# MoE output rows weighted at eviction and summed in DRAM by an accumulating indirect DMA, on one Trainium2 core

## Chip, cores and metric

The kernel runs on one core of a Trainium2 chip (trn2). The metric is the device time of one execution in microseconds; of several runs the median counts. The engines are TensorE (PE), VectorE (DVE), ScalarE (ACT), GpSimd (POOL) and SyncE (SP); 16 DMA engines move data for the queues of SP, ACT and POOL.

## What is computed

One encoder layer on two requests of 256 tokens, 512 tokens of 1,024 channels in float32. Attention, an mLSTM mixer and the projections come first and are not touched. Then comes the mixture of experts: each token is routed to 2 of 16 experts and receives the weighted sum of both.

```python
out = jnp.zeros_like(t)
for e in range(N_EXPERTS):
    he = jax.nn.silu(t @ w_gate[e]) * (t @ w_up[e])
    out = out + dense_w[:, e:e + 1] * (he @ w_down[e])
...
x = x + g2 * hier_moe(h2, ...)
```

`dense_w` has two entries other than zero in a row. A final RMS norm with a gain gives the output.

## The kernel before

The kernel is written engine by engine, with semaphores between the engines and no scheduler; the order of the instructions on each engine is the order of the code.

*Routing.* VectorE computes for each token its two experts, two weights (`topw`), and for both a tile (`tile_of`) and a place in it (`place_of`). A tile is 128 slots of one expert, filled from place 0 in the order of the tokens. Each expert has one tile at least, so there are 16 tiles or more in pairs; in these runs there are 16, which hold 1,024 token rows in 2,048 slots. From one-hot products (`hot_place`, `hot_tile`) TensorE builds `ids`: for each place and tile the token, 0 for an empty slot. `pos` is the way back: for each token its two row numbers in the tiles.

*Expert loop.* For each tile `s` GpSimd gathers the 128 token rows named by `ids` from `h2_rows` in DRAM into `xs` (two buffers, in turn), by an indirect DMA; `fetch(s, q)` waits until the rows of tile `s - 2` have been transposed (`xT_full`), copies one column of `ids` to `ids_now`, and issues the gather. SP loads the weights, 6 MB a tile. TensorE transposes the rows (`turn_x`), ScalarE and VectorE split them and every weight half into a high and a low part (`half_high` and `xsT_high` on ScalarE, `moe_low` and `xsT_low` on VectorE), and TensorE multiplies: gate and up of tile `s`, then down of tile `s - 1`. `he` is transposed and split too (`heT_high` on ScalarE, `heT_low` on VectorE). At the end of a step, `last_row` evicts the finished 1,024-column output row block of the tile before from PSUM to `ybuf` (the trace calls it `inout`, as it does `xs`): ScalarE the first 512 columns, VectorE the others. ScalarE then waits for VectorE's half and stores the block to `y_rows` in DRAM:

```python
act.activation(ybuf[:, q, 0:COLS], psum[:, 5, :], ACT.Copy).then_inc(y_act, 1)
act.wait_ge(y_act, s)
act.wait_ge(y_dve, s)
act.dma_start(y_rows[bass.ds((s + -1) * P, P), :], ybuf[:, q, :]).then_inc(y_stored[q], 16)
```

ScalarE's next instruction behind it is `heT_high`, for which `heT_low` on VectorE waits.

*Tail.* When the last block is stored, GpSimd issues eight gathers by `pos`: for each of four tiles of tokens two, into `pair`. ScalarE weights the first of the two, VectorE adds the second with its weight, multiplies by `g2`, adds to `x`, and normalises one tile behind; ScalarE stores the four outputs at the end.

*Zeros.* Early, beside the projections, SP stores 4 MB of zeros to the rows of `y_rows` that may never be written.

Of the kernel before, what the change touches and what calls it, by code (L numbers as in the profile page):

```python
# [35 lines left out]
P = 128  # L36
# [136 lines left out]
def list_groups():  # L173

    g = [("cT", "v"), ("gainT", "v"), ("ada0", "v"), ("ada1", "v"), ("modT0", "v"), ("ada2", "v"),
         ("modT1", "v"), ("ada3", "v"), ("modT2", "v"), ("modT3", "v")]
    g += [(f"xT{k}", "s") for k in range(KD)]
    for kind, what in STEPS:
        g += {"piece": lambda: finished_by(*what), "swap": lambda: [(f"swap{what}", "v")],
              "turn": lambda: [(f"modT{what}", "v")], "gateT": lambda: [("gateT", "s")],  # L180
              "values": lambda: [("av", "s")]}[kind]()
    for b in range(TT):
        bg = [(f"bg{4 * b + n}", "s") for n in range(4)]
        g += [(f"score{b}.{j}", "v") for j in range(PAIRS)]
# [15 lines left out]
    g += [("ids", "v")]  # L200
    return g
# [18 lines left out]
def hybrid_layer(nc, x_prompt, x_sample, c_prompt, c_sample, ada_w, ada_b, norm1_g, w_in, conv_w,  # L220
# [4 lines left out]
    with ctx:  # L225
# [61 lines left out]
        y_rows = nc.dram_tensor("y_rows", [2 * MAX_PAIRS * P, D], F32, kind="Internal").ap()  # L287
# [7 lines left out]
        def const(name):  # L295
# [57 lines left out]
        pair = ([mqkf[:, n * D:(n + 1) * D] for n in range(4)]  # L353
                + [slot3[:, n * D:(n + 1) * D] for n in range(4)])
        ids = placed_over("ids", "mvb", 0, [P, 2 * MAX_PAIRS], U32)
        pos = sb("pos", [P, TT, 2], U32)
# [6 lines left out]
        hot_tile = [route[:, 256 + n * 24:280 + n * 24] for n in range(2 * TT)]  # L363

# [65 lines left out]
        rows_stored = sem("rows_stored")  # L430
# [15 lines left out]
        pair_landed = [sem(f"pair_landed{i}") for i in range(2 * TT)]  # L446
        first_ready = sem("first_ready")
# [65 lines left out]
        def load_last_pair(eng):  # L513

            eng.wait_ge(tiles_ready, 1)
            return eng.value_load(tile_expert[0:1, 2 * MAX_PAIRS:2 * MAX_PAIRS + 1],
                                  min_val=MIN_PAIRS - 1, max_val=MAX_PAIRS - 1)

# [23 lines left out]
        def _(sp):  # L542
# [48 lines left out]
            for piece in PIECES[16:]:  # L591
                old = before_in_ring(piece)
                if old in SPLITS:
                    sp.wait_ge(low_ready, SPLITS.index(old) + 1)
                elif old is not None:
                    wait_used(sp, old)
                elif piece in ADA_PIECES:
                    wait_full(sp, f"xT{KD - 1}")
                load_piece(piece)
                if piece == ("aq", 3):  # L600

                    sp.wait_ge(zeros_ready, 1)
                    sp.dma_start(y_rows[2 * MIN_PAIRS * P:2 * MAX_PAIRS * P, :]
                                 .rearrange("(s p) d -> p s d", p=P),
                                 og[:, 0:2, :].rearrange("p a b -> p (a b)").rearrange("p (s d) -> p s d", s=1)
                                 .to_broadcast([P, 2 * (MAX_PAIRS - MIN_PAIRS), D])).then_inc(zeros_stored, 16)
# [44 lines left out]
            load_down(e, 1)  # L651


        @block.tensor
        def _(pe):
# [362 lines left out]
            def tile_step(s, q, fills, before):  # L1018
# [11 lines left out]
                if before:  # L1030
                    pe.wait_ge(y_act, s + -1)
                    pe.wait_ge(y_dve, s + -1)
# [20 lines left out]
            pe.wait_ge(y_act, last_pair * 2 + 1)  # L1053
            pe.wait_ge(y_dve, last_pair * 2 + 1)
# [13 lines left out]
        def _(act):  # L1068
# [303 lines left out]
            act.wait_ge(y_stored[1], last_pair * 16)  # L1372
            act.activation(ybuf[:, 1, 0:COLS], psum[:, 5, :], ACT.Copy).then_inc(y_act, 1)
            act.wait_ge(y_act, last_pair * 2 + 2)
            act.wait_ge(y_dve, last_pair * 2 + 2)
            act.dma_start(y_rows[bass.ds((last_pair * 2 + 1) * P, P), :], ybuf[:, 1, :]).then_inc(y_stored[1], 16)
            act.wait_ge(y_stored[0], last_pair * 16 + 16)
            act.wait_ge(y_stored[1], last_pair * 16 + 16)
            act.activation(small[:, 56:57], eps[:, :], ACT.Copy).then_inc(rows_stored, 1)


            def weight_first(t):
                act.wait_ge(pair_landed[2 * t], 16)
                act.activation(pair[2 * t], pair[2 * t], ACT.Copy, scale=topw[:, t, 0:1]).then_inc(first_ready, 1)

            weight_first(0)
            weight_first(1)
            for t in range(TT):
# [4 lines left out]
                if t + 2 < TT:  # L1393
                    weight_first(t + 2)
            for t in range(TT):
                act.wait_ge(y_ready, t + 1)
                r, tt = t // TPR, t % TPR
                act.dma_start(y_out[r][0, tt * P:(tt + 1) * P, :], xbuf[:, t, :]).then_inc(out_stored, 16)
# [4 lines left out]
        def _(dve):  # L1403
# [478 lines left out]
            for n in range(2):  # L1882
# [4 lines left out]
            link(dve.scalar_tensor_tensor(out=pos[:, :, :], in0=tile_of, scalar=float(P), in1=place_of,  # L1887
                                          op0=ALU.mult, op1=ALU.add))
# [9 lines left out]
            emptied(dve.tensor_copy(ids[:, :], bank("ids", 2 * MAX_PAIRS)))  # L1898
# [38 lines left out]
            low_half(0, 0, GATE, 0)  # L1937
            low_half(1, 1, GATE, 1)
# [40 lines left out]
            dve.wait_ge(y_stored[1], last_pair * 16)  # L1979
            dve.tensor_copy(ybuf[:, 1, COLS:D], psum[:, 6, :]).then_inc(y_dve, 1)  # L1980
# [23 lines left out]
        def _(pool):  # L2004
# [56 lines left out]

            def gather(q, idx):
                pool.indirect_dma_start(xs[:, q, :], None, h2_rows,
                                        bass.IndirectOffsetOnAxis(ap=idx, axis=0)).then_inc(xs_landed[q], 16)
# [4 lines left out]
            gather(1, ids[:, 1:2])  # L2069
            def fetch(s, q):  # L2070
# [13 lines left out]
            pool.wait_ge(rows_stored, 1)  # L2084
            for t in range(TT):
                for n in range(2):
                    pool.indirect_dma_start(pair[2 * t + n], None, y_rows,
                                            bass.IndirectOffsetOnAxis(ap=pos[:, t, n:n + 1], axis=0)
                                            ).then_inc(pair_landed[2 * t + n], 16)


def shape_constants():
# [40 lines left out]
    put(LATE, late, "tokid", i[:, None] + P * np.arange(TT)[None, :])  # L2133
# [22 lines left out]
```

## Time and profile before

| | us |
|---|---|
| median of 3 runs | 897.73 |
| lowest and highest | 895.46, 900.43 |
| the profiled execution | 894.43 |
| its span | 892.6 |

The profile is of one execution. A group line gives the busy time, the count and the mean of one kind of instruction; a timeline line gives its start in the span, its duration, and in brackets the idle time of the engine just before it and what ended that. Numbers in the names of buffers are left out. The landing of a DMA counts from the beginning of its issue. Matmul ends are modelled.

### The profile page before, as it was taken

To read this page: it belongs to the slowest core of one execution; us is meant where nothing else is said; L and a number is where in the kernel's file an instruction comes from. 1 tells how busy PE (TensorE), PEld (TensorE's weight loads), DVE (VectorE), ACT (ScalarE), POOL (GpSimd) and SP (SyncE) were. 2 spreads that over 40 slices of the span, in tenths; PEclk is the share of its full clock that TensorE was granted. 3 is DMA by queue.
4 is the path that set the end of the run, shared out by engine and by line. 5 is a ranking of instruction groups with operands and counts; after the bars stand their busy time and mean duration, and the time that the engine had idled before them with its cause. 6 is when DMAs were issued, how large, how long until landed. Compare 5 with 4: busy or idle time off the path is not lost.

```text
span 892.6 us, 10120 instructions
## 1 busy us (share of the span) xinstructions
PE 773.3 (87%) x3811; PEld 615.6 (69%) x3811; DVE 537.4 (60%) x670; ACT 391.6 (44%) x454; POOL 232.0 (26%) x123
## 2 busy tenths in 40 slices
PE   4598999969999999988799755899999999999920
PEld 2376777747788888767578734788888877888710
DVE  1355544340446454496703666788888888888827
ACT  1442222312324334242321423677677776777514
POOL 0253333323122232224923102123222332220030
PEclk9599999989799999999999666999999999999975
DMA  9787565537112121142310872799999999997343
GB/s 329 254 241 233 163 180 177 172 129 218 47 48 72 48 64 51 52 151 75 94 48 1 350 332 72 262 379 411 385 396 390 407 400 378 386 394 280 117 173 157
DMA packets 74976, 189.99 MB, mean 213 GB/s; under 512 B 12946, under 2 KB 43770, under 8 KB 68796
## 3 DMA queue, kind: packets, MB, share of 16 engines
q1 hardware_dynamic: 66336, 160.51, 49.8%
q0 software_dynamic: 4848, 17.59, 5.7%
q10 hardware_dynamic: 3756, 11.41, 3.2%
q8 instruction: 24, 0.39, 0.2%
q14 instruction: 12, 0.10, 0.0%
HBM read 172.71 MB, written 16.78 MB: 212 GB/s over the span
## 4 chain that ended last, share of the span: by engine, by line
PE 54%; DVE 22%; issue 13%; ACT 4%; DMA 4%; ACTq 1%; POOL 0%; SPq 0%; POOLq 0%; DVEq 0%
PE psum L666 39%; DVE moe_low L1905 11%; ACT half_high L1287 2%; DMA xbuf<-x_sample 2%; PE psum L719 2%; PE psum L737 2%; PE psum L896 2%; PE psum L834 1%; PE psum L658 1%; PE psum L876 1%; PE psum L759 1%; DVE slot L1518 1%; PE psum L855 1%; PE psum L846 1%; DVE xsT_low L1914 1%
## 5 line engine op out<-in xcount | busy, mean ns | idle before, releaser
L2020 POOL TENSOR_TENSOR low_ring<-front_ring,high_ring 128x1024 fp32r<-128x1024 f32 x54 | 131.4, 2435 | 320.5 <-ACT high_ring L1116 320.5
L1116 ACT ACTIVATE high_ring<-front_ring 128x1024 fp32r<-128x1024 f32 x54 | 57.1, 1058 | 233.7 <-PE psum L666 201.1
L666 PE MATMUL psum<-h_low,high_ring 128*128 128x512 f32 x312 | 118.2, 396 | 0.0
L666 PE MATMUL psum<-h_high,high_ring 128*128 128x512 f32 x312 | 116.9, 391 | 0.0
L666 PE MATMUL psum<-h_high,low_ring 128*128 128x512 f32 x280 | 114.4, 408 | 1.1 <-POOL h_low L2028 0.5
L1905 DVE TENSOR_TENSOR moe_low<-front_ring,half_high 128x2048 fp32r<-128x2048 f32 x48 | 107.9, 2285 | 10.3 <-ACT half_high L1287 10.3
L666 PE MATMUL psum<-half_high,xsT_low 128*128 128x512 f32 x256 | 103.2, 403 | 10.4 <-DVE xsT_low L1914 6.3
L666 PE MATMUL psum<-moe_low,xsT_high 128*128 128x512 f32 x256 | 101.2, 395 | 0.0
L666 PE MATMUL psum<-half_high,xsT_high 128*128 128x512 f32 x256 | 101.1, 395 | 0.0
L1287 ACT ACTIVATE half_high<-front_ring 128x2048 fp32r<-128x2048 f32 x48 | 91.1, 1915 | 8.4 <-PE psum L666 8.4
L1905 DVE TENSOR_TENSOR moe_low<-slots,half_high 128x2048 fp32r<-128x2048 f32 x32 | 73.1, 2286 | 13.1 <-ACT half_high L1287 13.1
L2074 POOL COPY ids_now<-ids 128x1 uint32 x14 | 25.8, 1844 | 172.2 <-PE psum L981 172.2
L666 PEld LDWEIGHTS psum<-h_low,high_ring 128*128 128x128 f32 x312 | 59.8, 192 | 11.9
L666 PEld LDWEIGHTS psum<-h_high,high_ring 128*128 128x128 f32 x312 | 58.9, 189 | 12.9 <-issue 0.2
L666 PEld LDWEIGHTS psum<-h_high,low_ring 128*128 128x128 f32 x280 | 53.0, 189 | 19.1 <-issue 5.2
L666 PEld LDWEIGHTS psum<-half_high,xsT_low 128*128 128x128 f32 x256 | 48.8, 191 | 23.4 <-issue 13.2
L1287 ACT ACTIVATE half_high<-slots 128x2048 fp32r<-128x2048 f32 x32 | 60.4, 1912 | 6.7 <-PE psum L666 6.7
L666 PEld LDWEIGHTS psum<-half_high,xsT_high 128*128 128x128 f32 x256 | 48.7, 190 | 10.9
L666 PEld LDWEIGHTS psum<-moe_low,xsT_high 128*128 128x128 f32 x256 | 48.9, 191 | 10.1
L666 PE MATMUL psum<-half_high,heT_low 128*128 128x512 f32 x128 | 51.6, 403 | 2.7 <-DVE heT_low L1926 2.7
L666 PE MATMUL psum<-half_high,heT_high 128*128 128x512 f32 x128 | 50.4, 394 | 0.0
L666 PE MATMUL psum<-moe_low,heT_high 128*128 128x512 f32 x128 | 50.4, 394 | 0.0
(269 smaller groups left out, 1325.7 us busy)
## 6 DMA issues: line engine op xcount, KB each, us to landing
front_ring<-w_down SPq DMA_DIRECT2D x16, 2048.0 KB, 11.4
front_ring<-w_in SPq DMA_DIRECT2D x34, 512.0 KB, 5.3
xbuf<-ada_w SPq DMA_DIRECT2D x32, 512.0 KB, 4.2
slot<-w_gate SPq DMA_DIRECT2D x8, 2048.0 KB, 10.1
slots<-w_up SPq DMA_DIRECT2D x8, 2048.0 KB, 9.9
slots<-w_gate SPq DMA_DIRECT2D x8, 2048.0 KB, 10.1
front_ring<-w_up SPq DMA_DIRECT2D x8, 2048.0 KB, 9.8
y_rows<-inout ACTq DMA_DIRECT2D x16, 512.0 KB, 11.2
```

Source lines behind the costliest of these rows:

```text
L658: mm = pe.matmul(out, lhs(k), rhs(k), start=(k == 0), stop=(k == count - 1))
L666: mm = pe.matmul(out, lhs(a, k), rhs(b, k), start=(start and k == 0 and a == 1), stop=(stop and k == count - 1 and (a, b) == (0, 0)))
L719: mm = pe.transpose(out[:, n, :], s, ident)
L737: mm = pe.matmul(bank(name)[g * QUAD:(g + 1) * QUAD, own], cT[:, 2 * j + n, :], w[:, n, own], start=(j == 0), stop=(j == 3))
L759: pe.matmul(bank(name), const("one").to_broadcast([P, P]), modrow[:, n % 2, :], start=True, stop=True).then_inc(psum_full, 1)
L834: mm = pe.matmul(bank(name)[:, (h % 2) * SEQ:(h % 2 + 1) * SEQ], rot[at:at + A_HD, 1 + j, b * P:(b + 1) * P], rot[at:at + A_HD, 0, r * SEQ ...
L896: mm = pe.matmul(bank(f"pv{b}")[:, h * 64:(h + 1) * 64], pTb[:, 2 * h + s, :], av[:, r * TPR + s, kv * 64:(kv + 1) * 64], start=(s == 0), ...
L1116: act.activation(dst, src.rearrange("p (k n) -> p k n", k=KD), ACT.Copy).then_inc(high_ready, 1)
L1287: act.activation(half_high[place], half_of(slot, h), ACT.Copy).then_inc(half_split, 1)
L1905: dve.tensor_tensor(low_of(slot, h), half_of(slot, h), half_high[place].bitcast(F32), ALU.subtract).then_inc(low_dve, 1)
L2020: pool.tensor_tensor(low, src, high.bitcast(F32), ALU.subtract).then_inc(low_ready, 1)
L2074: pool.tensor_copy(ids_now[:, q:q + 1], ids[:, bass.ds(s, 1)])
```

## The change

- The rows are weighted when they are evicted: ScalarE's and VectorE's halves are multiplied by a weight per slot, `w_now[:, q]`. The weights per slot come from one more one-hot product (`slot_w`), eight small VectorE products and eight matmuls behind `ids`. GpSimd copies one column of `slot_w` per tile.
- ScalarE's store to `y_rows` goes. GpSimd adds the block to `y_sum` (512 token rows in DRAM, zeroed early) by an indirect DMA with `compute_op=add`, whose destination rows are the tile's `ids`. It waits for each such DMA to land before it goes on, as two tiles can hold the same token.
- Empty slots have the id 1,024 and not 0; with `bounds_check` both the gather and the addition skip them. `xs` is cleared once.
- The eight gathers, `pos`, ScalarE's weighting and VectorE's first addition in the tail go. SP loads the four tiles of `y_sum`, and stores two of the four outputs. The zero store shrinks from 4 MB to 2 MB.

```diff
@@ tensor
+            name = "slot_w"
+            wait_bank(pe, name)
+            pe.wait_ge(hot_weights_ready, 2 * TT)
+            product(name, bank(name, 2 * MAX_PAIRS), lambda n: hot_place[n], lambda n: hot_weight[n], 2 * TT)
...
-            wait_emptied(pe, "ids")
-            wait_emptied(pe, "rank")
+            wait_emptied(pe, "slot_w")
@@ scalar, last_row
                 act.wait_ge(half_used, half_count(s, DOWN, 1) + 1)
+                act.wait_ge(w_ready, s)
                 if stored is not None:
-                    act.wait_ge(y_stored[q], stored * 16)
-                act.activation(ybuf[:, q, 0:COLS], psum[:, 5, :], ACT.Copy).then_inc(y_act, 1)
-                act.wait_ge(y_act, s)
-                act.wait_ge(y_dve, s)
-                act.dma_start(y_rows[bass.ds((s + -1) * P, P), :], ybuf[:, q, :]).then_inc(y_stored[q], 16)
+                    wait_added(act, q, stored)
+                act.activation(ybuf[:, q, 0:COLS], psum[:, 5, :], ACT.Copy, scale=w_now[:, q:q + 1]).then_inc(y_act, 1)
@@ vector, routing and last_row
-            link(dve.scalar_tensor_tensor(out=pos[:, :, :], in0=tile_of, scalar=float(P), in1=place_of,
-                                          op0=ALU.mult, op1=ALU.add))
...
-            emptied(dve.tensor_copy(ids[:, :], bank("ids", 2 * MAX_PAIRS)))
+            emptied(dve.tensor_scalar(ids[:, :], bank("ids", 2 * MAX_PAIRS), float(2 * TOK), None, ALU.add))
+            for t in range(TT):
+                for n in range(2):
+                    dve.tensor_scalar(hot_weight[2 * t + n], lc["iota"][:, 0:2 * MAX_PAIRS], tile_of[:, t, n:n + 1],
+                                      topw[:, t, n:n + 1], ALU.is_equal, ALU.mult).then_inc(hot_weights_ready, 1)
...
+                dve.wait_ge(w_ready, s)
                 if stored is not None:
-                    dve.wait_ge(y_stored[q], stored * 16)
-                dve.tensor_copy(ybuf[:, q, COLS:D], psum[:, 6, :]).then_inc(y_dve, 1)
+                    wait_added(dve, q, stored)
+                dve.tensor_scalar(ybuf[:, q, COLS:D], psum[:, 6, :], w_now[:, q:q + 1], None, ALU.mult
+                                  ).then_inc(y_dve, 1)
@@ vector, tail
-                a, b = pair[2 * t], pair[2 * t + 1]
-                dve.wait_ge(first_ready, t + 1)
-                dve.wait_ge(pair_landed[2 * t + 1], 16)
-                link(dve.scalar_tensor_tensor(out=a, in0=b, scalar=topw[:, t, 1:2], in1=a, op0=ALU.mult, op1=ALU.add))
+                a = y_sums[t]
+                dve.wait_ge(sums_landed[t], 16)
                 link(dve.tensor_tensor(a, a, g2b[:, t // TPR, :], ALU.mult))
                 dve.tensor_tensor(xbuf[:, t, :], xbuf[:, t, :], a, ALU.add).then_inc(x2_ready, 1)
@@ gpsimd
+            pool.memset(xs, 0.0).then_inc(xs_cleared, 1)
...
-                pool.indirect_dma_start(xs[:, q, :], None, h2_rows,
-                                        bass.IndirectOffsetOnAxis(ap=idx, axis=0)).then_inc(xs_landed[q], 16)
+                pool.indirect_dma_start(xs[:, q, :], None, h2_rows, bass.IndirectOffsetOnAxis(ap=idx, axis=0),
+                                        bounds_check=TOK - 1, oob_is_err=False).then_inc(xs_landed[q], 16)
...
+            def add_rows(m, q, stored, weights=True):
+                pool.wait_ge(y_act, m + 2)
+                pool.wait_ge(y_dve, m + 2)
+                pool.tensor_copy(dest_now[:, q:q + 1], ids[:, bass.ds(m, 1)])
+                pool.drain()
+                pool.indirect_dma_start(y_sum, bass.IndirectOffsetOnAxis(ap=dest_now[:, q:q + 1], axis=0),
+                                        ybuf[:, q, :], None, bounds_check=TOK - 1, oob_is_err=False,
+                                        compute_op=ALU.add).then_inc(y_stored[q], 16)
+                wait_added(pool, q, stored)
+                if weights:
+                    pool.tensor_copy(w_now[:, q:q + 1], slot_w[:, bass.ds(m + 2, 1)]).then_inc(w_ready, 1)
...
-            with pool.Fori(1, last_pair + 1) as i:
-                fetch(i * 2, 0)
-                fetch(i * 2 + 1, 1)
+            with pool.Fori(2, last_pair) as i:
+                fetch(i * 2 + 2, 0)
+                add_rows(i * 2 + -2, 0, i)
+                fetch(i * 2 + 3, 1)
+                add_rows(i * 2 + -1, 1, i)
+            add_rows(last_pair * 2 + -2, 0, last_pair)
+            add_rows(last_pair * 2 + -1, 1, last_pair)
+            add_rows(last_pair * 2, 0, last_pair + 1, False)
+            add_rows(last_pair * 2 + 1, 1, last_pair + 1, False)
```

`wait_added(eng, q, n)` is `eng.wait_ge(y_stored[q], n * 16)`.

On GpSimd, the body of the expert loop had these rows for two tiles (`inout<-h_rows` is the gather into `xs`):

```order
L2074 ISA [waits xT_full]
L2074 COPY ids_now<-ids 128x1
L2063 DMA inout<-h_rows,ids_now 128x1024
L2074 ISA [waits xT_full]
L2074 COPY ids_now<-ids 128x1
L2063 DMA inout<-h_rows,ids_now 128x1024
```

and has now, for the first tile of the two (`mvb<-mvb` is the copy of the weight column, `y_sum<-inout` the addition):

```order
L2100 ISA [waits xT_full]
L2100 COPY ids_now<-ids 128x1
L2085 DMA inout<-h_rows,ids_now 128x1024
L2109 ISA [waits y_dve,y_act]
L2109 COPY dest_now<-ids 128x1
L2111 DMA y_sum<-inout,dest_now 512x1024
L527 REGISTER_ALU
L2116 ISA [waits y_stored0]
L2116 COPY mvb<-mvb 128x1
```

The gather of the next tile stands behind two more waits, one for the evictions and one for the landing of the addition.

On ScalarE, the end of a step in the loop before (`inout<-psum` is the eviction):

```order
L1287 ACTIVATE half_high_59<-slots 128x2048
L1308 REGISTER_ALU
L1310 ISA
L1311 ACTIVATE inout<-psum 128x512
L1314 ISA
L1314 DMA y_rows<-inout 128x1024
L1302 ACTIVATE heT_high<-psum 128x512
```

and now:

```order
L1311 ACTIVATE half_high_59<-slots 128x2048
L1332 REGISTER_ALU
L527 ISA
L1336 ACTIVATE inout<-psum,mvb 128x512
L1326 ACTIVATE heT_high<-psum 128x512
```

`heT_high` follows the eviction with nothing between.

## Rows read from the trace of the kernel before

**Rows 1.** The page, busy time of the engines over the whole span.
```profile
PE 773.3 (87%) x3811; PEld 615.6 (69%) x3811; DVE 537.4 (60%) x670; ACT 391.6 (44%) x454; POOL 232.0 (26%) x123
```
**Rows 2.** Windows: length; PE, PEld, DVE, ACT, POOL busy; clock, DMA share, GB/s.
```profile
568.00:587.00 19.00, 18.56 (x78) 15.18 (x79) 16.27 (x11) 13.22 (x9) 4.26 (x3) 0.91 0.79 310
...
717.20:736.00 18.80, 18.20 (x84) 14.95 (x84) 16.43 (x12) 13.49 (x10) 4.92 (x2) 1.00 0.99 394
```
**Rows 3.** Waits from 600 to 850 us: who <- whom: total, times, longest.
```profile
ACT heT_high L1302 <- DVE inout L1935: 44.1, 14, 3.6
DVE heT_low L1926 <- ACT heT_high L1302: 17.2, 14, 1.3
...
DVE moe_low L1905 <- ACT half_high L1287: 14.5, 13, 1.1
...
PE psum L666 <- DVE xsT_low L1914: 3.6, 6, 0.7
```
**Rows 4.** Timeline of DVE, then of ACT, in one step.
```profile
681.99 0.68 DVE L1935 COPY inout<-psum 128x512 f32<-128x512 f32 x1
683.93 0.69 DVE L1926 TENSOR_TENSOR heT_low<-psum,heT_high 128x512 fp32r<-128x512 f32 x1 [1.26 <-ACT heT_high L1302]
685.74 6.70 DVE L1905 TENSOR_TENSOR moe_low<-front_ring,half_high 128x2048 fp32r<-128x2048 f32 x3 [1.12 <-ACT half_high L1287]
...
683.30 0.60 ACT L1302 ACTIVATE heT_high<-psum 128x512 fp32r<-128x512 f32 x1 [3.57 <-DVE inout L1935]
```
**Rows 5.** POOL in one step; its gathers of the loop; landing of the one at 583.6.
```profile
692.54 2.14 POOL L2074 COPY ids_now<-ids 128x1 uint32 x1 [12.97 <-PE psum L981]
695.53 2.75 POOL L2063 DMA_INDIRECT inout<-h_rows,ids_now  x1 [0.84 <-issue]
...
L2074 POOL COPY ids_now<-ids x14: 181/2115/2278, 549.4 to 785.9; 128x1 uint32 x14
L2063 POOL DMA_INDIRECT inout<-h_rows,ids_now x14: 962/2755/2770, 551.4 to 789.0; - x14
...
DMA to landing us min/median/max: 4.1/13.5/14.5
...
DMA to landing us min/median/max: 8.4/8.4/8.4
```
**Rows 6.** DMA issues with us to landing, and PE's longest wait from 40 to 110.
```profile
front_ring<-w_up_attn SPq DMA_DIRECT2D x4, 512.0 KB, 3.5
...
y_rows<-og SPq DMA_DIRECT2D x1, 4096.0 KB, 15.5
...
PE psum L737 <- DVE rot_pT L1537: 2.8, 1, 2.8
```
**Rows 7.** Start of the expert loop, timeline of DVE, POOL and PE.
```profile
539.04 0.30 DVE L1894 TENSOR_SCALAR mvb<-mvb,hm 128x24 f32<-128x24 f32 x1
539.24 0.29 DVE L1892 TENSOR_SCALAR rot_pT<-mvb,hm 128x128 f32<-128x128 f32 x1
...
541.63 2.26 POOL L2063 DMA_INDIRECT inout<-h_rows,ids  x1 [34.68 <-DVE ids L1898]
...
547.29 1.95 PE L981 MATMUL psum<-early,inout 128*128 128x128 f32 x8 [6.71 <-DMA inout<-h_rows,ids]
```
**Rows 8.** The tail, timeline of DVE, ACT and POOL.
```profile
855.57 0.69 DVE L1980 COPY inout<-psum 128x512 f32<-128x512 f32 x1 [5.98 <-PE psum L666]
...
859.22 0.20 ACT L1379 ACTIVATE small<-eps 128x1 f32<-128x1 f32 x1 [3.05 <-DMA y_rows<-inout]
...
859.69 0.94 POOL L2087 DMA_INDIRECT mqk<-y_rows,pos  x1 [67.95 <-ACT small L1379]
...
866.68 1.28 DVE L1995 SCALAR_TENSOR_TENSOR mqk<-mqk,mvb 128x1024 f32<-128x1024 f32 x1 [10.41 <-DMA mqk<-y_rows,pos]
868.00 1.23 DVE L1996 TENSOR_TENSOR mqk<-mqk,og 128x1024 f32<-128x1024 f32 x1
...
886.15 1.29 DVE L1987 SCALAR_TENSOR_TENSOR xbuf<-xbuf,small,g1b 128x1024 f32<-128x1024 f32 x1
```

More of the change, by code:

```diff
@@ L351, in hybrid_layer @@
         sqjunk = hTf[:, 0:1024]
-        pair = ([mqkf[:, n * D:(n + 1) * D] for n in range(4)]
-                + [slot3[:, n * D:(n + 1) * D] for n in range(4)])
+        y_sums = [slot3[:, n * D:(n + 1) * D] for n in range(TT)]
         ids = placed_over("ids", "mvb", 0, [P, 2 * MAX_PAIRS], U32)
-        pos = sb("pos", [P, TT, 2], U32)
         topw = mvf[:, 32:40].rearrange("p (t n) -> p t n", n=2)
@@ L363, in hybrid_layer @@
         hot_tile = [route[:, 256 + n * 24:280 + n * 24] for n in range(2 * TT)]
+        hot_weight = [route[:, 448 + n * 24:472 + n * 24] for n in range(2 * TT)]
+        slot_w = mvf[:, 64:64 + 2 * MAX_PAIRS]
+        w_now = mvf[:, 96:98]
+        dest_now = placed_over("dest_now", "mvb", 104, [P, 2], U32)
         moe_slot = [slot3[:, :], slots45[:, 0, :], front_ring[:, 1, :], slots45[:, 1, :],
@@ L429, in hybrid_layer @@
         zeros_stored = sem("zeros_stored")
-        rows_stored = sem("rows_stored")
+        xs_cleared = sem("xs_cleared")
+        hot_weights_ready = sem("hot_weights_ready")
+        w_ready = sem("w_ready")
+        sums_landed = [sem(f"sums_landed{i}") for i in range(TT)]
         xs_landed = [sem(f"xs_landed{i}") for i in range(2)]
@@ L445, in hybrid_layer @@
         y_stored = [sem(f"y_stored{i}") for i in range(2)]
-        pair_landed = [sem(f"pair_landed{i}") for i in range(2 * TT)]
-        first_ready = sem("first_ready")
         x2_ready = sem("x2_ready")
@@ L651, in _ @@
             load_down(e, 1)
+            sp.wait_ge(half_used, half_count(last_pair * 2, GATE, 1) + 1)
+            wait_added(sp, 0, last_pair + 1)
+            wait_added(sp, 1, last_pair + 1)
+            for t in range(TT):
+                sp.dma_start(y_sums[t], y_sum[t * P:(t + 1) * P, :]).then_inc(sums_landed[t], 16)
+            for t in (1, 3):
+                sp.wait_ge(y_ready, t + 1)
+                sp.dma_start(y_out[t // TPR][0, t % TPR * P:(t % TPR + 1) * P, :], xbuf[:, t, :]
+                             ).then_inc(out_stored, 16)
         @block.tensor
@@ L1371, in _ @@
             act.wait_ge(half_used, last_pair * 12 + 12)
[L1372 to L1387, printed above, removed]
+            act.wait_ge(w_ready, last_pair * 2 + 2)
+            wait_added(act, 1, last_pair)
+            act.activation(ybuf[:, 1, 0:COLS], psum[:, 5, :], ACT.Copy, scale=w_now[:, 1:2]).then_inc(y_act, 1)
+            act.activation(small[:, 56:57], eps[:, :], ACT.Sqrt)
             for t in range(TT):
@@ L1392, in _ @@
                                bias=eps[:, 0:1]).then_inc(x2_root, 1)
-                if t + 2 < TT:
-                    weight_first(t + 2)
-            for t in range(TT):
+            for t in (0, 2):
                 act.wait_ge(y_ready, t + 1)
-                r, tt = t // TPR, t % TPR
-                act.dma_start(y_out[r][0, tt * P:(tt + 1) * P, :], xbuf[:, t, :]).then_inc(out_stored, 16)
+                act.dma_start(y_out[t // TPR][0, t % TPR * P:(t % TPR + 1) * P, :], xbuf[:, t, :]
+                              ).then_inc(out_stored, 16)
             act.wait_ge(out_stored, 16 * TT)
@@ L1897, in _ @@
             wait_full(dve, "ids")
-            emptied(dve.tensor_copy(ids[:, :], bank("ids", 2 * MAX_PAIRS)))
+            emptied(dve.tensor_scalar(ids[:, :], bank("ids", 2 * MAX_PAIRS), float(2 * TOK), None, ALU.add))
+            for t in range(TT):
+                for n in range(2):
+                    dve.tensor_scalar(hot_weight[2 * t + n], lc["iota"][:, 0:2 * MAX_PAIRS], tile_of[:, t, n:n + 1],
+                                      topw[:, t, n:n + 1], ALU.is_equal, ALU.mult).then_inc(hot_weights_ready, 1)
             def low_half(n, place, slot, h):
@@ L2069, in _ @@
             gather(1, ids[:, 1:2])
+            wait_emptied(pool, "slot_w")
+            for m in range(2):
+                pool.tensor_copy(w_now[:, m:m + 1], slot_w[:, m:m + 1]).then_inc(w_ready, 1)
             def fetch(s, q):
@@ L2076, in fetch @@
                 gather(q, ids_now[:, q:q + 1])
-            last_pair = load_last_pair(pool)
-            with pool.Fori(1, last_pair + 1) as i:
-                fetch(i * 2, 0)
-                fetch(i * 2 + 1, 1)
[L2084 to L2089, printed above, removed]
+            def add_rows(m, q, stored, weights=True):
[9 more added lines that the diff above has]
+                    pool.tensor_copy(w_now[:, q:q + 1], slot_w[:, bass.ds(m + 2, 1)]).then_inc(w_ready, 1)
+            last_pair = load_last_pair(pool)
+            pool.wait_ge(zeros_stored, 16)
+            fetch(2, 0)
+            fetch(3, 1)
+            fetch(4, 0)
+            add_rows(0, 0, 1)
+            fetch(5, 1)
+            add_rows(1, 1, 1)
+            with pool.Fori(2, last_pair) as i:
[7 more added lines that the diff above has]
+            add_rows(last_pair * 2 + 1, 1, last_pair + 1, False)
 def shape_constants():
@@ L2132, in shape_constants @@
     put(LATE, late, "iota4", (np.arange(4) - 64.0)[None, :])
-    put(LATE, late, "tokid", i[:, None] + P * np.arange(TT)[None, :])
+    put(LATE, late, "tokid", i[:, None] + P * np.arange(TT)[None, :] - 2.0 * TOK)
     return {"early_consts": early, "late_consts": late}
```

30 lines of the change are left out of this document (19 added, 11 removed).

## The prediction

> **What bounds the kernel now.** I read the busy line of the page first: TensorE has work for 87% of the span [rows 1], far ahead of every other engine. Then the windows of single tile steps of the expert loop. A step lasts 18.6 to 18.9 us; one of them, 18.8 us long, holds 84 matmuls and transposes and 18.2 us of TensorE work, at a DMA share of 0.99 [rows 2]. So TensorE idles 0.5 to 0.6 us a step and the DMA engines are almost never free. VectorE has 16.4 us of work in the same step: it is second, with about 2.4 us of idle time.
>
> The waits of the loop say what makes those gaps [rows 3]. ScalarE waits 3.6 us at the longest, 44.1 us in 14 steps, for VectorE's eviction, because `last_row` stores the whole output row from ScalarE's queue and needs both halves. Its next work, `heT_high`, starts late; VectorE waits 1.3 us for that and 1.1 us for the weight half behind it. In time order [rows 4]: VectorE's eviction at 681.99, ScalarE's `heT_high` at 683.30 after 3.57 us idle, VectorE's `heT_low` at 683.93 after 1.26 idle and its next weight half at 685.74 after 1.12 idle. At the end of its sequence VectorE makes the low part of the next tile's input, `xsT_low`, and that is what TensorE itself waits for, 0.7 us at the longest.
>
> GpSimd is nearly idle in the loop: one index copy and one gather per tile [rows 5]. Both are long only because VectorE is busy: the copy took 181 ns at its shortest and 2115 in the median, the indirect issue 962 and 2755. A gather landed 13.5 us after its issue began in the median and 4.1 at the least.
>
> **The change, part by part.** The profiled execution took 894.4 us against a median of 897.7; I make the sum against the former and carry the difference over to the median.
>
> *Loop, ScalarE and VectorE.* The store and its wait for VectorE leave ScalarE (14 such waits, [rows 3]). `heT_high` can then start about 3.5 us sooner, and VectorE's two idle times, 1.26 + 1.12 = 2.4 us a step, go [rows 4]. The eviction with a scale has the shape of the one it replaces (0.68 us), so I cost it at nothing. VectorE then needs about 16.4 us of a step and its input split comes ahead of TensorE's need. What is late next is TensorE itself, with 18.2 us of work. So the gain is not 2.4 or 3.5 us a step but the gap, 0.5 us, in 13 full steps: 6.5 us. Bounds: 0, if the gap is TensorE's own, to 8 us, if 0.6 goes in every step.
>
> *Loop, GpSimd and its queue.* This is what can undo it. Per tile GpSimd now does a gather, then waits for the eviction, copies the destination list, issues the accumulating scatter, **waits for it to land**, copies the next weight column, and only then turns to the next gather, which is queued behind that wait. One issue as now costs 2.14 + 0.84 + 2.75 = 5.7 us [rows 5]; with VectorE out of the way it would be 0.18 + 0.84 + 0.96 = 2.0. The landing after the end of the issue is 13.5 - 2.8 = 10.7 us for 128 rows in the loaded loop and 4.1 - 1.0 = 3.1 on idle queues. The weight copy is 0.2 to 2.2 us. Ends: 2.0 + 2.0 + 3.1 + 0.2 = 7.3 us and 5.7 + 5.7 + 10.7 + 2.2 = 24.3 us a tile, against a step of 18.2.
>
> I take 5.7 for the gather; 4.5 for the scatter's issue, since its copy comes right behind the eviction, where VectorE reads PSUM; 1.2 for the weight copy, midway; and for the landing 3.1 plus half of the 7.6 us that the load adds, 6.9 us, since 1,024 rows on 16 tiles leave 64 of 128 slots filled. That is 18.3 us, just a step. No trace here shows an accumulating transfer: a plain gather of the same rows is the nearest row, and its two ends stand for it.
>
> There is slack besides. An eviction needs the weight column and the free row buffer that the scatter two tiles earlier leaves, so 2 x 18.2 = 36.4 us less the scatter's own 4.5 + 6.9 + 1.2: about 24 us (18 us at the upper end). A gather is asked for two steps ahead as well. With 0.1 us of lag a step over 12 steps nothing is felt: cost 0.
>
> The Trainium skill, "DMA: Bandwidth & Descriptors", section "Anatomy of one DMA", puts one such transfer at 2.0 us plus its bytes at 436 GB/s: 3.2 us for 128 rows, an estimate. The idle queue's 3.1 us bears that out and the loaded queue's 10.7 does not; by it 64 rows would land in 2.6 us, a tile would cost GpSimd 14 us, and the sum would stay as it is.
>
> *Start of the loop.* The position list goes (0.2 us). Eight small products of 128x24, about 0.2 us apart like those now [rows 7], a 24-column matmul group and a copy come between the id list and the first weight halves. They are covered by the first gather, for which TensorE waits 6.71 us until 547.29 [rows 7]; if that cover went they would cost some 2 us. The first gather's issue (2.26 us) was held up by a weight half which now starts later, so it may end 1.3 us sooner. I take -1 us, bounds -1.5 and +1. The clearing of the gather buffer falls in GpSimd's 34.68 us idle time ahead of that gather.
>
> *Early zero store.* 2 MB in place of 4 MB, landing in 15.5 us [rows 6]. In that stretch TensorE's longest wait is on VectorE, 2.8 us [rows 6], and none is on a DMA: nothing gained.
>
> *Tail.* Now: VectorE's last eviction ends at 856.26; store, ScalarE's wait (3.05 us), eight gathers issued from 859.69; VectorE's first sum at 866.68, after 10.41 us idle [rows 8]. After: an unblocked copy and issue, 2.0 to 2.9 us; a landing of 3.1 us or somewhat more, as the destination is read too: 4.5; then SP's load of 512 KB, 3.5 us as for the weights of that size [rows 6]. That is 856.3 + 2.4 + 4.5 + 3.5 = 866.7: no gain and no loss. The scatter before it starts some 6 us earlier, as long as a last down projection takes, and should be out of the way. Behind it VectorE has three operations a row tile and not four: the one of 1.28 us goes, 1.3 with its gap, four times: 5.2 us. The other three follow one another as before (868.00 to 886.15, [rows 8]). Tail: -5 us, bounds -8 (the lists land like the quickest) and 0 (5 us more for the accumulation).
>
> Sum: -6.5 + 0 - 1 - 5 = -12.5 us: 881.9 for the profiled execution, **885** for the median.
>
> **Rivals.**
>
> *GpSimd becomes the bound (slower).* The valid slots of a tile are its first ones, so the rows may crowd on some DMA engines, and the last to finish sets the landing. Then the landing stays at 10.7 us. The tile costs GpSimd 5.7 + 5.7 + 10.7 + 2.2 = 24.3 us, 6 over the step; the slack of 18 us is gone after three tiles, and for the nine tiles left the step follows GpSimd. A longer step thins the DMA load: the gather issued at the end of a step with a share of 0.79 [rows 2] landed after 8.4 us [rows 5], 5.6 after its issue. Between those two points a step of 21.2 us is where share (0.86) and landing (7.5) agree with 13.6 us of issues and copies. 9 x (21.2 - 18.7) = +22, less 1.5 for the first steps and 6 for start and tail: +15 us, **913**. It decides from about 8 us of landing upward. For it: half of the gathers in this trace took 13.5 us or more, and the scatter waits in line with them. Against it: the slack and the half-empty tiles.
> The Trainium skill, the same page, section "The descriptor swizzle", has partitions 0 to 63 served by eight of the sixteen engines: by that rule a half-filled tile still gives each of eight engines eight rows, which is this rival. No run here shows the mapping.
>
> *The skip saves nothing, or the addition costs double.* If empty slots still take their turn in the queue, or each added row takes two, gather and scatter of one tile share GpSimd's queue and the scatter also waits for the gather's rest. I put 1.3 us more on the step of the rival above: 22.5 us, 9 x 3.8 = 34, less 7.5: +27 us, **925**.
>
> *The gains are hidden.* The 0.5 us gap is TensorE's, and the scatter's landing eats the tail: -1 and -2: **895**.
>
> **Chances.** The forecast 0.50 (own range 878 to 893), GpSimd as the bound 0.27, the skip without effect 0.08, gains hidden 0.15. Half a per cent, 4.5 us, is about what a measurement of this kernel can tell from no change. Faster by more: 0.50; within it: 0.15; slower: 0.35. The range for 8 in 10 goes from 878 to 922: it holds nearly all of the forecast, all of the hidden case and most of the GpSimd case with its unknown landing.
>
> **What would show it.** Right: steps of 18.2 us with ScalarE's wait on VectorE's eviction gone from the list of waits; GpSimd's weight copies waiting less than 8 us for a scatter; evictions that wait for TensorE, not for GpSimd; VectorE's first tail operation near 867 less the loop's gain, and 15.5 us from there to its last, in place of 20.8. Wrong: evictions on ScalarE or VectorE released by GpSimd's weight copy; steps above 19 us after the fourth tile; TensorE waiting for gathers. The first of these with landings above 8 us is the GpSimd rival.

## The result, and the profile after

The changed kernel took 909.3 us in the median of 4 runs (906.28 to 911.79), the kernel before 897.5 us beside it: a ratio of 1.013, with a 95% interval of 1.0085 to 1.017. It is slower by 11.8 us where 12.5 us less was forecast. The profiled execution took 908.4 us, its span 906.5 us against 892.6. One run of the first experiment, of 897.7 us, fell into a slower state of the chip and stands in no ratio.

The first view is the page of the kernel after: engine totals, and the chain of work that ended last, by engine and by line. Below it stands the chain by engine of the kernel before.

```profile
PE 785.2 (87%) x3827; PEld 624.6 (69%) x3827; DVE 537.2 (59%) x675; ACT 389.8 (43%) x451; POOL 245.9 (27%) x164
...
PE 50%; DMA 17%; issue 15%; DVE 10%; POOLq 3%; ACT 2%; POOL 2%; SPq 0%; ACTq 0%; DVEq 0%
PE psum L686 36%; DMA y_sum<-inout,dest_now 14%; POOLq L2110 2%; PE psum L678 2%; DMA xbuf<-x_sample 2%; PE psum L757 2%; PE psum L739 2%; PE psum L916 2%; PE psum L854 1%; PE psum L896 1%; PE psum L779 1%; DVE slot L1528 1%; PE psum L875 1%; PE psum L866 1%; PE psum L767 1%
```
```profile
PE 54%; DVE 22%; issue 13%; ACT 4%; DMA 4%; ACTq 1%; POOL 0%; SPq 0%; POOLq 0%; DVEq 0%
```

TensorE's share is as before [rows 1], and GpSimd is busy for no more than 27%. Yet a sixth of the chain is DMA time, where it was 4%, and 14% is the landing of the addition, `y_sum<-inout,dest_now`. The chain in order of time (start, length, what) shows one tile so:

```profile
661.53 1.08 POOLq L2110
662.81 9.90 issue
673.48 8.19 DMA y_sum<-inout,dest_now
```

Line 2110 is the `drain` between the copy of the destination list and the addition. Its own row stands beside the issue of the gather (661.55 to 662.61); the 9.90 us in which GpSimd stands at it are counted under "issue". From 605.7 to 883.8 us the chain is made of such pieces, some short copies and some evictions of 0.7 us, with no matmul among them. A busy share says nothing of an engine that stands still on the path.

`xsT_low` is made once per tile, so its first and last start measure the loop. First the kernel before, then after; columns are min/median/max ns, and first and last start in us.

```profile
L1914 DVE TENSOR_TENSOR xsT_low<-psum,xsT_high x16: 1211/1216/1225, 550.3 to 828.2; 128x1024 fp32r<-128x1024 f32 x16
```
```profile
L1926 DVE TENSOR_TENSOR xsT_low<-psum,xsT_high x16: 1214/1218/1225, 547.4 to 846.9; 128x1024 fp32r<-128x1024 f32 x16
```

This splits the 13.9 us of span. The start gave 2.9 us (547.4 against 550.3). The 15 steps cost 21.6 us (299.5 against 277.9). What comes behind the last split gave 4.8 us (906.5 - 846.9 = 59.6 against 892.6 - 828.2 = 64.4). Only the loop went wrong, and not from its beginning: single starts in the timeline give steps of 17.2 to 18.4 us for the first six, and 20.5 to 23.5 us for the nine behind them.

The waits of the kernel after from 600 to 850 us, in the columns of [rows 3]:

```profile
POOL mvb L2116 <- DMA y_sum<-inout,dest_now: 100.5, 12, 12.2
POOL y_sum L2111 <- issue: 88.4, 11, 10.7
ACT inout L1336 <- POOL mvb L2116: 38.0, 9, 8.1
...
DVE inout L1948 <- POOL mvb L2116: 16.2, 7, 5.5
...
PE psum L1005 <- DMA inout<-h_rows,ids_now: 11.5, 4, 3.6
```

ScalarE's 44.1 us of waiting for VectorE's eviction [rows 3] is gone from the list. In its place ScalarE's eviction waits 38.0 us and VectorE's 16.2 us for GpSimd's weight copy, which stands behind the landing of the addition. The second row was in no forecast: GpSimd stands still for 8.0 us ahead of each addition, and no semaphore is named.

The last row is how much of this TensorE meets directly: it waits 11.5 us for gathers, which GpSimd issues late. It waits 7.0 us more, five times, for weight halves that VectorE splits late, behind its eviction. And its clock falls: after the longest wait for a gather, 3.57 us until 672.65, matmuls take 0.63 us and not 0.39, and the granted clock from 669 to 680 us is 0.69, which is a part of the stretch at 1.2 in place of 2.4 GHz. In six of the nine late steps the clock was 0.91 to 0.94; in the kernel before it was 1.00 from 600 to 850 us.

GpSimd's timeline over two tiles shows where it stands still:

```profile
684.67 1.06 POOL L2085 DMA_INDIRECT inout<-h_rows,ids_now  x1 [0.90 <-DVE inout L1948]
685.73 0.20 POOL L2109 COPY dest_now<-ids 128x1 uint32 x1
691.91 3.01 POOL L2111 DMA_INDIRECT y_sum<-inout,dest_now  x1 [5.98 <-issue]
704.11 0.18 POOL L2116 COPY mvb<-mvb 128x1 f32 x1 [9.19 <-DMA y_sum<-inout,dest_now]
704.24 0.18 POOL L2100 COPY ids_now<-ids 128x1 uint32 x1
705.32 1.06 POOL L2085 DMA_INDIRECT inout<-h_rows,ids_now  x1 [0.89 <-DVE inout L1948]
706.37 0.20 POOL L2109 COPY dest_now<-ids 128x1 uint32 x1
715.89 1.96 POOL L2111 DMA_INDIRECT y_sum<-inout,dest_now  x1 [9.31 <-issue]
```

Between the destination copy and the addition lie 6.0 and 9.3 us. The DMA view of these two gathers alone (count, then us from issue to landing) gives their landings:

```profile
inout<-h_rows,ids_now POOLq DMA_INDIRECT x1, 6.4
...
inout<-h_rows,ids_now POOLq DMA_INDIRECT x1, 9.7
```

The gathers landed at 684.67 + 6.4 = 691.1 and 705.32 + 9.7 = 715.0. The additions began 0.8 and 0.9 us later, which is the ordinary length of the drain, as ahead of the gathers (0.90 and 0.89). In all 12 tiles whose drain found a gather in flight the distance is 0.82 to 0.94 us. It looks as if the drain were held until the gather in flight has landed; the experiments put that to the test.

Last the tail: VectorE, and GpSimd's last two additions.

```profile
873.55 0.75 DVE L1998 TENSOR_SCALAR inout<-psum,mvb 128x512 f32<-128x512 f32 x1 [5.97 <-PE psum L686]
887.18 1.23 DVE L2012 TENSOR_TENSOR slot<-slot,og 128x1024 f32<-128x1024 f32 x1 [12.88 <-DMA slot<-y_sum]
...
901.38 1.28 DVE L2005 SCALAR_TENSOR_TENSOR xbuf<-xbuf,small,g1b 128x1024 f32<-128x1024 f32 x1
```
```profile
870.32 1.57 POOL L2111 DMA_INDIRECT y_sum<-inout,dest_now  x1 [0.89 <-issue]
876.71 0.19 POOL L2109 COPY dest_now<-ids 128x1 uint32 x1 [4.83 <-DMA y_sum<-inout,dest_now]
877.78 1.57 POOL L2111 DMA_INDIRECT y_sum<-inout,dest_now  x1 [0.89 <-issue]
```

VectorE's tail work is 15.5 us long (887.18 to 902.66) as forecast, but begins after 12.9 us idle and not 10.4 [rows 8]. The last eviction ended at 874.3; the addition of the tile before held GpSimd until 876.7. With no gather in flight the drain took 0.89 us here.

### The profile page after: what moved, and what is told of

The parts are those of the page before. It is cut to its first block, busy times and chain, and to the rows that moved or that the text cites. A ratio compares the mean times of both kernels' runs of the same rounds, so it can differ in the third digit from the quotient of the medians.

```text
span 906.5 us, 10241 instructions
## 1 busy us (share of the span) xinstructions
PE 785.2 (87%) x3827; PEld 624.6 (69%) x3827; DVE 537.2 (59%) x675; ACT 389.8 (43%) x451; POOL 245.9 (27%) x164
## 4 chain that ended last, share of the span: by engine, by line
PE 50%; DMA 17%; issue 15%; DVE 10%; POOLq 3%; ACT 2%; POOL 2%; SPq 0%; ACTq 0%; DVEq 0%
PE psum L686 36%; DMA y_sum<-inout,dest_now 14%; POOLq L2110 2%; PE psum L678 2%; DMA xbuf<-x_sample 2%; PE psum L757 2%; PE psum L739 2%; PE psum L916 2%; PE psum L854 1%; PE psum L896 1%; PE psum L779 1%; DVE slot L1528 1%; PE psum L875 1%; PE psum L866 1%; PE psum L767 1%
## 5 line engine op out<-in xcount | busy, mean ns | idle before, releaser
L1311 ACT ACTIVATE half_high<-front_ring 128x2048 fp32r<-128x2048 f32 x48 | 91.4, 1917 | 16.2 <-PE psum L686 16.2
L686 PEld LDWEIGHTS psum<-h_high,high_ring 128*128 128x128 f32 x312 | 58.8, 188 | 12.9 <-issue 0.2
L2111 POOL DMA_INDIRECT y_sum<-inout,dest_now x16 | 41.3, 2584 | 93.7 <-issue 93.7
L686 PE MATMUL psum<-half_high,heT_low 128*128 128x512 f32 x128 | 54.2, 424 | 1.7 <-DVE heT_low L1938 1.7
L686 PE MATMUL psum<-moe_low,heT_high 128*128 128x512 f32 x128 | 52.7, 412 | 0.0
L686 PE MATMUL psum<-half_high,heT_high 128*128 128x512 f32 x128 | 52.5, 410 | 0.0
```

The lines of the kernel that those rows point to most:

```text
L686: mm = pe.matmul(out, lhs(a, k), rhs(b, k), start=(start and k == 0 and a == 1), stop=(stop and k == count - 1 and (a, b) == (0, 0)))
L1311: act.activation(half_high[place], half_of(slot, h), ACT.Copy).then_inc(half_split, 1)
L2111: pool.indirect_dma_start(y_sum, bass.IndirectOffsetOnAxis(ap=dest_now[:, q:q + 1], axis=0), ybuf[:, q, :], None, bounds_check=TOK - 1, oo ...
```

## The experiments

The theory: the drain is held until the gather in flight has landed, so each tile carries both landings one behind the other. The rivals: the addition itself is what takes long; the DMA load sets the landings whatever the order; the loop had no gain to give.

**Without that drain.** The destination list is copied together with the gather's list, ahead of the gather and under its drain. The last four additions, which have no gather ahead of them, keep theirs.

```diff
 def fetch(s, q, m=None):
     pool.tensor_copy(ids_now[:, q:q + 1], ids[:, bass.ds(s, 1)])
+    pool.tensor_copy(dest_now[:, q:q + 1], ids[:, bass.ds(m, 1)])
     pool.drain()
     gather(q, ids_now[:, q:q + 1])
 def add_rows(...):
-    pool.tensor_copy(dest_now[:, q:q + 1], ids[:, bass.ds(m, 1)])
-    pool.drain()
+    pool.tensor_copy(spare[:, q:q + 1], ids[:, bass.ds(m + 1, 1)])
     pool.indirect_dma_start(y_sum, ..., compute_op=ALU.add)
```

> The changed kernel, but the destination list of a tile is copied ahead of the gather, under the gather's own drain; before the scatter a copy of the same kind stays (into a spare column), without a drain behind it. Theory A, the drain is held until the gather in flight has landed: the gap between that copy and the scatter's issue falls from 5.6 to 10.7 us to under 1 us; the scatter then shares the queue with the gather and lands after 9 to 12 us in place of 8.3; GpSimd's tile costs 15 to 17 us, below TensorE's 18.2; evictions no longer wait for GpSimd's weight copy; steps of 18.2 us, and 880 to 889 us. Theory B, the queue itself takes no scatter while a gather is under way: the same 6 to 10 us stand before the scatter's issue or in its duration, and the time stays at 905 us or more.

Measured: 887.0 us in the median of 5 runs (884.1 to 897.7), a ratio to the kernel before of 0.989 (0.985 to 0.993). Without this one drain a loss of 12 us becomes a gain of 9. The same kernel again, with more runs:

> The same kernel as the first run, for a profile of a fast run: steps of 18.2 us while GpSimd has slack; with gather and scatter in one queue a scatter lands 12 to 16 us after its issue, so that GpSimd's tile costs 18 to 20 us and some evictions late in the loop still wait for it; 884 to 889 us.

Measured: 889.1 us in 10 runs, ratio 0.991 (0.987 to 0.994). Its timeline of GpSimd:

```profile
717.82 1.05 POOL L2086 DMA_INDIRECT inout<-h_rows,ids_now  x1 [1.00 <-DVE inout L1949]
718.88 0.20 POOL L2113 COPY spare<-ids 128x1 uint32 x1
719.24 1.60 POOL L2117 DMA_INDIRECT y_sum<-inout,dest_now  x1 [0.17 <-issue]
736.19 0.72 POOL L2122 COPY mvb<-mvb 128x1 f32 x1 [15.35 <-DMA y_sum<-inout,dest_now]
```

The addition starts 0.17 us behind the copy. In exchange it now lands after 17 us (median 15.6 from its issue), beside the gather. A tile costs GpSimd some 19 us. The steps average (828.0 - 548.8) / 15 = 18.6 us, as before the change: 17.3 to 18.4 in the first eight and up to 20.4 behind them; what this version gains over the kernel before lies at the start and in the tail.

**The drain back.** One line more than the last kernel, behind the copy to `spare`, which nothing reads:

```diff
     pool.tensor_copy(spare[:, q:q + 1], ids[:, bass.ds(m + 1, 1)])
+    pool.drain()
     pool.indirect_dma_start(y_sum, ..., compute_op=ALU.add)
```

> As the kernel without the drain, with the one drain back behind the spare copy. Theory A: a gap of 5 to 10 us ahead of the scatter again, steps of about 21 us, 906 to 912 us. If the place of the list's copy were the cause and not the drain: under 1 us of gap and 880 to 889 us.

Measured: 905.1 us (one run), 16 to 18 us more. Its timeline has the gap again:

```profile
661.87 0.20 POOL L2113 COPY spare<-ids 128x1 uint32 x1
671.55 1.66 POOL L2118 DMA_INDIRECT y_sum<-inout,dest_now  x1 [9.49 <-issue]
```

and its waits (600 to 850 us) the same row for it and the same late evictions:

```profile
POOL y_sum L2118 <- issue: 87.0, 12, 10.0
ACT inout L1337 <- POOL mvb L2123: 38.6, 9, 6.2
```

So this one line, the drain, decides between loss and gain. That it is not all of the cost is seen next.

**A plain write.** The changed kernel without `compute_op`: rows overwrite what is there, so the sum over a token's two experts is left out.

```diff
-    ybuf[:, q, :], None, bounds_check=TOK - 1, oob_is_err=False, compute_op=ALU.add)
+    ybuf[:, q, :], None, bounds_check=TOK - 1, oob_is_err=False)
```

> The changed kernel with a plain write in place of the addition (leaves out the addition, so that a token keeps one expert's row). If the addition costs no more than a copy of as many rows: landing of the scatter 7.5 to 8.5 us in the median, 905 to 911 us. If the read of the destination is what makes the landing long: 6 us or less, two us a tile less, and 890 us or less.

Measured: 895.2 us (one run), some 13 us less than the profiled execution of the changed kernel, and between the two expectations: the landing was 8.5 us in the median, no shorter than the 8.3 of the additions, at shorter steps. GpSimd's two last rows:

```profile
866.25 0.18 POOL L2109 COPY dest_now<-ids 128x1 uint32 x1 [5.82 <-DVE inout L1998]
867.34 0.97 POOL L2111 DMA_INDIRECT y_sum<-inout,dest_now  x1 [0.90 <-issue]
```

On idle queues the plain write was issued in 0.97 us and landed 3.2 us after its issue began, the adding one in 1.57 and 6.0 us: the addition costs 2.8 us a tile there. The drain's gap stays (80.5 us over 12 tiles), so the addition is a second part of the cost, and not the cause of the gap.

**The loop's gain alone.** The kernel before, with ScalarE's store and its wait moved behind `heT_high`; nothing else is changed.

```diff
     act.activation(ybuf[:, q, 0:COLS], psum[:, 5, :], ACT.Copy).then_inc(y_act, 1)
-    act.wait_ge(y_act, s)
-    act.wait_ge(y_dve, s)
-    act.dma_start(y_rows[...], ybuf[:, q, :]).then_inc(y_stored[q], 16)
...
     empty_he()
+    store_row(s, 1 - q)
```

> The kernel before, with ScalarE's wait for VectorE's half and the store moved behind the split of the transposed product: the loop's part of the change alone. If VectorE's idle time sets TensorE's gap: steps of 18.2 in place of 18.7 us, 6 to 7 us less, 890 to 892 us. If the gap is TensorE's own: 896 to 899 us.

Measured: 890.6 us in 10 runs, ratio 0.9935 (0.991 to 0.996), 5.6 us less. Of ScalarE's 44.1 us this is left (waits, 600 to 850 us):

```profile
ACT half_high L1287 <- DVE inout L1938: 5.3, 3, 2.0
```

The 5.6 us (3.3 to 8.3 by the interval) agree with the first term of the forecast, 6.5. Its profile shows less of it in the loop itself:

```profile
L1917 DVE TENSOR_TENSOR xsT_low<-psum,xsT_high x16: 1215/1218/1225, 550.8 to 825.9; 128x1024 fp32r<-128x1024 f32 x16
```

The 15 steps take 275.1 us against 277.9: the first is 1.5 us longer, and the 14 behind it are 4.3 us shorter, 0.3 us a step where 0.5 was taken.

**Addition first.** Both lists are copied under one drain, then the addition is issued, then the gather, then the landing awaited.

```diff
     pool.tensor_copy(dest_now[:, q:q + 1], ids[:, bass.ds(m, 1)])
+    pool.tensor_copy(ids_now[:, q:q + 1], ids[:, bass.ds(s, 1)])
     pool.drain()
     pool.indirect_dma_start(y_sum, ..., compute_op=ALU.add)
+    gather(q, ids_now[:, q:q + 1])
     wait_added(pool, q, stored)
```

> The changed kernel with the order on GpSimd turned round: both lists copied under one drain, then the scatter of tile m, then the gather of tile m + 4 behind it, then the wait for the scatter. If only the order of the two transfers and the drain between them is the trouble: the scatter lands 7 to 10 us after its issue, as it has nothing ahead of it in its queue; GpSimd's tile costs 12 to 14 us and GpSimd is idle before the next eviction; no eviction waits for a weight copy; steps of 18.2 to 18.4 us; 879 to 885 us, below the kernel before and the one without the drain. If the load of the weights makes any scatter slow (the theory of GpSimd as the bound with a landing of 10.7 us or more): landings of 13 us or more, steps of 19 us or more, 890 us or more.

Measured: 889.6 us in 9 runs, ratio 0.990 (0.987 to 0.993): no better than without the drain, and short of what was expected. The waits from 600 to 850 us:

```profile
POOL mvb L2122 <- DMA y_sum<-inout,dest_now: 108.9, 14, 10.0
POOL y_sum L2115 <- issue: 53.6, 13, 6.4
```

The addition now lands in 11.9 us in the median, but the gather behind it in 16.8, after it, and the next drain is held for that: 4.1 us a tile.

**A full gather.** The same, but the gather takes all 128 rows; an empty slot brings row 511.

```diff
+    dve.tensor_scalar(ids_all[:, :], bank("ids", 2 * MAX_PAIRS), float(2 * TOK), float(TOK - 1), ALU.add, ALU.min)
-    pool.indirect_dma_start(xs[:, q, :], None, h2_rows, ..., bounds_check=TOK - 1, oob_is_err=False)
+    pool.indirect_dma_start(xs[:, q, :], None, h2_rows, ...)
```

> As the one before, but the gather brings all 128 rows (an empty slot takes row 511, which no later step uses). If the skip of the empty slots shortens a transfer: the gather lands 3 to 4 us later than with the skip (about 11 to 13 us in place of 8 to 9). If the filled rows crowd on half the engines, or skipped rows take their turn: the same landing within 1 us. The time is the same in both, within 3 us, as no step waits for the gather.

Measured: 885.7 us (one run). The gather landed in 16.2 us in the median against 16.8 with the skip: leaving out half of the rows did not shorten it there, behind an addition and under the weights' load. On nearly idle queues the first two gathers landed in 4.5 and 6.0 us here, and in 4.1 and 5.6 with the skip in the changed kernel. Whether the rows left crowd on some DMA engines, or skipped slots keep their turn, no run tells.

**Drain with nothing in flight.** Order per tile: addition, its landing, the lists' copies, drain, gather.

```diff
+    pool.tensor_copy(ids_now[:, q:q + 1], ids[:, bass.ds(s, 1)])
     pool.indirect_dma_start(y_sum, ..., compute_op=ALU.add)
     wait_added(pool, q, stored)
     pool.tensor_copy(w_now[:, q:q + 1], slot_w[:, bass.ds(m + 2, 1)])
+    pool.tensor_copy(dest_now[:, 1 - q:2 - q], ids[:, bass.ds(m + 1, 1)])
+    pool.drain()
+    gather(q, ids_now[:, q:q + 1])
```

> GpSimd's order per tile: wait for the evictions, copy the list of the gather to come, addition at once with the destination list copied a tile earlier (no drain ahead of it), wait for its landing, weight copy, next destination list, drain with nothing in flight, gather. Theory (a drain on GpSimd is held by whatever transfer of its own queue is in flight, and else costs 0.8 to 0.9 us): the idle time ahead of the gather is under 1.2 us in every tile and that ahead of the addition under 0.3; the addition is asked for 12 us or more after the gather before it, so that it mostly finds the queue empty, and lands in 8 to 11 us in the median; a tile costs GpSimd 13 to 15 us, steps are 18.2 to 18.5 us, evictions do not wait for GpSimd, and the tail is about 1 us shorter: 879 to 886 us. Rival (the landing under the weights' load is the limit, drain or not): additions land in 13 us and more in the median, steps come to 19 us or more after the sixth, evictions wait for GpSimd, 888 us or more.

Measured: 906.4 us in 6 runs, ratio 1.012 (1.0075 to 1.017): the rival's side. The profile is of a run of 901.6 us, at the lower end. GpSimd's timeline from its first addition on:

```profile
565.75 1.02 POOL L2085 DMA_INDIRECT inout<-h_rows,ids_now  x1 [0.90 <-issue]
587.70 0.18 POOL L2111 COPY ids_now<-ids 128x1 uint32<-128x1 uint32 x1 [20.93 <-DVE inout L1948]
588.49 3.74 POOL L2114 DMA_INDIRECT y_sum<-inout,dest_now  x1 [0.61 <-issue]
604.42 0.54 POOL L2119 COPY mvb<-mvb 128x1 f32<-128x1 f32 x1 [12.19 <-DMA y_sum<-inout,dest_now]
604.90 0.18 POOL L2121 COPY dest_now<-ids 128x1 uint32<-128x1 uint32 x1
606.09 1.05 POOL L2085 DMA_INDIRECT inout<-h_rows,ids_now  x1 [1.01 <-DVE inout L1948]
```

The drain behaves as the theory says: it takes 1.0 us with nothing in flight. But the first addition, issued 22.7 us after the gather before it, took 15.9 us to land. So an addition does not need a gather ahead of it to be slow. The other additions of the loop are no test of that: GpSimd came late to them, the evictions were done, and they were issued 2.5 to 4.5 us after the gather and not 12 us or more. And the gather now stands behind that landing and comes late for TensorE (waits, 600 to 850 us):

```profile
PE psum L1005 <- DMA inout<-h_rows,ids_now: 19.8, 8, 6.6
```

What the landing goes with is seen in windows of the changed kernel, each from the issue of one addition to GpSimd's next copy (length; busy times as in [rows 2]; clock, DMA share, GB/s):

```profile
617.70:631.69 13.99, 13.99 (x64) 11.48 (x63) 12.56 (x8) 10.89 (x8) 2.77 (x1) 1.00 1.00 368
646.22:660.35 14.13, 14.13 (x69) 11.68 (x67) 11.19 (x7) 7.92 (x5) 1.91 (x2) 1.00 0.99 349
673.48:681.82 8.34, 8.34 (x30) 6.82 (x29) 3.66 (x3) 2.94 (x2) 3.40 (x1) 0.69 0.63 198
715.89:724.05 8.16, 8.16 (x34) 6.71 (x33) 5.91 (x5) 2.94 (x2) 1.96 (x1) 0.79 0.65 221
```

At a share of 0.99 and more these take 14 us, at 0.63 to 0.65 some 8.2, and on idle queues it was 6.0. The number of rows in a tile does not explain it: the last two are the fourth and the sixth tile, and with the addition first (and a gather behind it) the same tiles took 12.9 and 12.5 us, at shares of 0.98 and 0.96. Nor does the share fix the length: one plain write took 6.9 us at 0.99. So the rival of the DMA load holds beside the theory: the drain adds the gather's landing to each tile, and the landings go with the load. That the load is the cause is argued from these windows; no run changed it alone. In the changed kernel it looks as if the steps grew until such thinner stretches appeared between two tiles' weights.

## Why the prediction was wrong

**The loop's gain: right in kind, and somewhat too large.** ScalarE's wait went, and the first steps of the changed kernel last about 18 us. Of the 6.5 us forecast the separate run shows 5.6 in the median, and its profile 2.8 between the first and the last input split.

**GpSimd's cost of 0: wrong, by one term.** The sum of 18.3 us a tile was 5.7 for the gather, 4.5 for the addition's issue, 6.9 for its landing and 1.2 for the weight copy. From 605.8 to 833.0 us, ten tiles, GpSimd's groups and waits give: gather 0.4 + 0.9 + 1.2 = 2.5; the addition's issue 0.4 for the copy, **8.2 held in the drain** and 2.8 = 11.4; landing 8.4; weight copy 0.5; together 22.7. Two terms were too dear by 3.9 us, the landing 1.5 too cheap, and the step "4.5 for the scatter's issue" failed by 6.9. Its upper end, 5.7, did not hold it either: it was taken from a copy, a drain and a gather [rows 5] that found nothing of GpSimd's in flight. That a second transfer follows while the first still flies is what the change adds, and no row of before showed it. The order of the instructions did: gather, copy, drain, addition.

**The slack of 24 us: right in kind.** It was eaten at the first tiles, which took GpSimd 27 to 29 us each under the full DMA load. Behind them the step follows GpSimd: its seven tiles from 684.7 to 833.1 us take 21.2 us each, and so do the seven steps from 698.4 to 846.9. All three signs of being wrong came: evictions released by the weight copy, steps above 19 us, TensorE waiting for gathers. The rival "GpSimd becomes the bound" says this, with 21.2 us a step and 913 us; steps of about 21 us and 909 us were measured. It got there by a landing of 7.5 us and 13.6 us of issues and copies; its form was right, but the time lies in the drain, and that its number came so near is partly luck. Its point of 8.4 us at a share of 0.79 is the share of the whole step [rows 2]; during that flight, from 583.6 to 592.0 us, the share was 0.92. Its chance of 0.27 was too low for a cost with an unseen wait in it.

**Start: right, and some more.** The first input split came 2.9 us sooner, where 1 was taken and 1.5 the bound. 1.2 us of it is the gather's issue (1.08 us against 2.26, [rows 7]), as argued. Some 1.9 us were gained earlier: VectorE's first operation behind the mixer already starts at 487.2 and not 489.1. The halved zero store lies ahead of that, but no run changed it alone, so it is open whether its cost of nothing was right.

**Tail: right in size, 4.1 us from the last eviction's end to the span's end where 5 was taken.** VectorE's part fell as forecast. The 10.4 us ahead of it became 12.9, as the addition before was not "out of the way": GpSimd came 2.4 us late to the last one. That one's landing of 4.4 us behind its issue met the 4.5. The rest of the 4.1, 1.3 us, lies behind VectorE's last operation (3.8 us to the end of the span against 5.2), which the forecast left out.

**The sum.** -2.9 at the start, +21.6 in the loop, -4.8 behind it. Taking the drain away gives the loop back 20.3 of the 21.6 us (279.2 us in the repetition) and the sign of the forecast, 889 against 885 us. That the loop's own gain is not kept there is probably the landing under load: 15.6 us and a cycle of some 19 leave GpSimd no slack, and the steps grow from the ninth on. Two sums in turn, so that an addition need not wait for the one before, were not tried.

## What to carry to other kernels

Ahead of each indirect DMA on GpSimd, ask what the same engine has in flight: a drain that guards a small index list also waits for a big transfer, so copy the lists of both transfers under one drain, at a point where nothing flies. An engine at 27% busy can still be the bound when its queue holds waits for landings; add up its cycle with the waits in it, with the landing taken at the DMA share of that stretch, and compare it with the step. And do not put a transfer that another engine needs soon behind such a landing, as the last experiment did.

## What the runs showed of the hardware

- A drain on GpSimd lasts until GpSimd's indirect DMA in flight has landed, and 0.8 to 0.9 us more (gaps of 1.6 to 10.7 us in the changed kernel; 0.9 to 1.0 with nothing in flight).
- An accumulating indirect DMA of one tile's rows landed 6.0 us after its issue began on idle queues, a plain one 3.2; its issue took 1.57 us against 0.97.
- Skipping the empty half of a gather's slots did not shorten its landing behind an addition in the loaded loop (16.8 us in the median with the skip, 16.2 without).
- An addition whose queue was empty took 15.9 us to land at a DMA share of 0.98 (last experiment), and 8.0 us at 0.65 (changed kernel).
- After a wait of 3.57 us TensorE's matmuls took 0.63 us and not 0.39, at a granted clock of 0.69 from 669 to 680 us.
